# Hybrid encoder layer on eight cores: keys of the last block ahead of seven value tiles, value stores in pairs, ten slots for the own weights

## The diff under test

TensorE computes one value tile of block 2, then all keys of block 3, then the other three value tiles of block 2 and the four of block 3. The input of block 3 is loaded and split right behind that of block 2. Values are stored in pairs of tiles, each pair with a semaphore of its own. The own weights have ten slots instead of eight; the first four lie in the key weights' space and are loaded once the last keys are done. They are split six tiles ahead. The order of the DMA queue is changed to match, and VectorE no longer splits two own weights in front of the own mean. The diff, cut to its core:

```diff
-OWN_SLOTS = 8
-OWN_REUSED = (0, 1, 4, 5, 6, 7, 1, 4)
-OWN_AHEAD = 4
+OWN_SLOTS = 10
+OWN_REUSED = (4, 5, 6, 7, 8, 9)
+OWN_LOADS = 8
+OWN_AHEAD = 6
...
-        OWN_AT = [X0 + 16512, X0 + 16512 + 8 * K, 16 * K, 24 * K] + [X1 + 8 * K * i for i in range(4)]
+        OWN_AT = [8 * K * i for i in range(4)] + [X0 + 16512, X0 + 16512 + 8 * K] + [X1 + 8 * K * i for i in range(4)]
...
-            def store_v(b):
+            def store_v(b, pair):
+                two, kts = slice(2 * pair, 2 * pair + 2), slice(4 * b + 2 * pair, 4 * b + 2 * pair + 2)
                 for n, ready in enumerate((v_hi_ready, v_lo_ready)):
-                    sp.wait_ge(ready, 4 * (b + 1))
-                    sp.dma_start(v_dram[n, :, 4 * b:4 * b + 4], v_part[n][:, :, :].bitcast(FP32)).then_inc(v_stored, 16)
-
-            for b in range(BLOCKS):
+                    sp.wait_ge(ready, 4 * b + 2 * pair + 2)
+                    sp.dma_start(v_dram[n, :, kts], v_part[n][:, two].bitcast(FP32)).then_inc(v_pair_stored[pair], 16)
+
+            for b in range(2):
                 store_k(b)
-                if b + 2 < BLOCKS:
-                    for i in range(PAIRS):
-                        load_x(b + 2, i)
-                if b == BLOCKS - 2:
-
-                    sp.wait_ge(v_done, 4 * (BLOCKS - 1))
-                    sp.dma_start(xo_raw[:, :, :], x_own_t).then_inc(xo_loaded, 16)
-                    for n in range(2):
-                        sp.dma_start(wo_raw[n][:, :, :], w_own[n]).then_inc(wo_loaded[n], 16)
-                if b < BLOCKS - 1:
-                    store_v(b)
+                for i in range(PAIRS):
+                    load_x(b + 2, i)
+                store_v(b, 0)
+                store_v(b, 1)
...
+            store_k(2)
+            store_k(3)
...
             sp.wait_ge(k_done, HEADS * BLOCKS)
-            load_own(2)
-            load_own(3)
-            sp.wait_ge(k_stored, 16 * 4 * BLOCKS)
-            load_k(0)
-            sp.wait_ge(v_done, 4 * BLOCKS)
-            for n in range(4, OWN_SLOTS):
+            for n in range(4):
                 load_own(n)
+            store_v(2, 0)
+            store_v(2, 1)
+            sp.wait_ge(v_done, 4 * (BLOCKS - 1))
+            sp.dma_start(xo_raw[:, :, :], x_own_t).then_inc(xo_loaded, 16)
+            load_own(4)
+            load_own(5)
+            store_v(3, 0)
             sp.wait_ge(bias_stored, 16)
             load_window(0)
-            store_v(BLOCKS - 1)
-            for n in range(OWN_SLOTS, OWN_SLOTS + 4):
+            sp.wait_ge(v_done, 4 * BLOCKS)
+            for n in range(6, OWN_SLOTS):
                 load_own(n)
+            store_v(3, 1)
+            sp.wait_ge(own_done, 2)
+            load_k(0)
+            load_own(10)
+            load_own(11)
             for n, ready in enumerate((q_hi_ready, q_lo_ready)):
...
-            for n in range(OWN_SLOTS + 4, OWN_TILES):
-                load_own(n)
+            load_own(12)
+            load_own(13)
             sp.wait_ge(q_loaded, 16 * 8)
             load_window(1)
+            load_own(14)
+            load_own(15)
             load_k(1)
...
@@ ScalarE
-            for b in range(1, BLOCKS):
-                keep_row(b)
-                split_k(b)
-                for tt in range(4):
-                    v_hi(b, tt)
-                    if b + 1 < BLOCKS:
-                        split_x(b + 1, tt)
-                    elif tt == 0:
-                        own_x_hi()
-                    elif tt == 1:
-                        own_squares()
-                    if b == BLOCKS - 1 and tt:
-                        split_own(tt - 1)
+            keep_row(1)
+            split_k(1)
+            for tt in range(4):
+                v_hi(1, tt)
+                split_x(2, tt)
+            for i in range(PAIRS):
+                split_x(3, i)
+            keep_row(2)
+            split_k(2)
+            v_hi(2, 0)
+            keep_row(3)
+            split_k(3)
+            for tt in range(1, 4):
+                v_hi(2, tt)
+                split_own(tt - 1)
+            split_own(3)
+            for tt in range(4):
+                v_hi(3, tt)
+                if tt == 0:
+                    own_x_hi()
+                    own_squares()
+                elif tt >= 2:
+                    split_own(tt + 2)
...
@@ VectorE
-            for b in range(BLOCKS):
+            for b in (0, 1):
                 if b:
-                    mean_of(b)
-                    split_k(b)
+                    mean_of(1)
+                    split_k(1)
                     for tt in range(4):
-                        v_lo(b, tt)
-                        if b + 1 < BLOCKS:
-                            split_x(b + 1, tt)
-                        else:
-                            own_part(tt)
+                        v_lo(1, tt)
+                        split_x(2, tt)
+                    split_x(3, 0)
+                    split_x(3, 1)
+                    mean_of(2)
+                    split_x(3, 2)
+                    split_x(3, 3)
+                    split_k(2)
+                    v_lo(2, 0)
+                    mean_of(3)
+                    split_k(3)
+                    for tt in range(1, 4):
+                        v_lo(2, tt)
+                        split_own(tt - 1)
+                    split_own(3)
+                    for tt in range(4):
+                        v_lo(3, tt)
+                        own_part(tt)
...
-            split_own(OWN_AHEAD - 1)
-            split_own(OWN_AHEAD)
             dve.wait_ge(own_stat_ready, 1)
...
@@ TensorE
                 spread_of(b)
-                for tt in range(4):
+                for tt in range(4) if b == 1 else range(1) if b == 2 else ():
                     values_of(b, tt)
+            for tt in range(1, 4):
+                values_of(2, tt)
+            for tt in range(4):
+                values_of(3, tt)
```

More of the change, by code:

```diff
@@ L221, in tile_bank @@
         def tile_bank(n):
-            return banks[:, TILE_BANKS[n] if n < OWN_SLOTS else 4 + n % 4]
+            return banks[:, TILE_BANKS[n] if n < len(TILE_BANKS) else 4 + n % 4]
         gain_loaded, const_loaded, rel_loaded = map(sem, ("gain_loaded", "const_loaded", "rel_bias_and_onehot_loaded"))
@@ L229, in build @@
         x_loaded = [sems(f"x_loaded_{i}", PAIRS) for i in range(2)]
-        first_loaded = sems("first_x_and_wk_loaded", KT)
+        first_loaded = sems("first_x_and_wk_loaded_and_v_stored", KT)
         w_rows_loaded = sems("w_v_w_out_and_w_down_loaded", DOWN_SLOTS)
@@ L239, in build @@
             sem, ("k_done", "k_scaled_ready", "k_hi_ready", "k_lo_ready", "k_stored"))
-        v_done, v_hi_ready, v_lo_ready, v_stored = map(sem, ("v_done", "v_hi_ready", "v_lo_ready", "v_stored"))
-        xo_loaded, wo_loaded = sem("xo_loaded"), sems("wo_loaded", OWN_SLOTS)
+        v_done, v_hi_ready, v_lo_ready = map(sem, ("v_done", "v_hi_ready", "v_lo_ready"))
+        v_pair_stored, V_BEFORE = first_loaded[4:6], 32
+        xo_loaded, wo_loaded = sem("xo_loaded"), sems("wo_loaded", OWN_LOADS)
         xo_hi_ready, xo_lo_ready, wo_hi_ready, wo_lo_ready = map(sem, ("xo_hi_ready", "xo_lo_ready", "wo_hi_ready", "wo_lo_ready"))
@@ L335, in _ @@
                     sp.dma_start(bias_dram, bias_sb[:, :]).then_inc(bias_stored, 16)
+            store_k(2)
+            store_k(3)
             def load_own(n):
+                if n >= OWN_LOADS:
+                    sp.wait_ge(wo_hi_ready, n - OWN_LOADS + 1)
                 if own_before(n):
                     sp.wait_ge(own_done, own_before(n)[-1] + 1)
-                sp.dma_start(wo_raw[own_slot(n)][:, :, :], w_own[n]).then_inc(wo_loaded[own_slot(n)], 16)
+                sp.dma_start(wo_raw[own_slot(n)][:, :, :], w_own[n]).then_inc(wo_loaded[n % OWN_LOADS], 16)
             def load_window(h):
@@ L384, in _ @@
                                      q_nat[n][DH * c:DH * c + DH].bitcast(FP32)).then_inc(q_loaded, 16)
-            for n in range(OWN_SLOTS + 4, OWN_TILES):
-                load_own(n)
+            load_own(12)
+            load_own(13)
             sp.wait_ge(q_loaded, 16 * 8)
             load_window(1)
+            load_own(14)
+            load_own(15)
             load_k(1)
-            sp.wait_ge(v_stored, 16 * 2 * BLOCKS)
+            for pair in range(2):
+                sp.wait_ge(v_pair_stored[pair], V_BEFORE + 32 * BLOCKS)
             load_v(0, 0)
@@ L504, in head_root @@
                 nc.gpsimd.tensor_tensor(head_rstd[:, :], head_mean[:, :], neg_half[:, 0:TILES], ALU.pow).then_inc(head_rstd_ready, 1)
-            pool.wait_ge(wo_lo_ready, OWN_SLOTS)
-            for n in range(OWN_SLOTS, OWN_TILES):
+            pool.wait_ge(wo_lo_ready, OWN_LOADS)
+            for n in range(OWN_LOADS, OWN_TILES):
                 pool.wait_ge(wo_hi_ready, n + 1)
@@ L561, in split_own @@
             def split_own(n):
-                act.wait_ge(wo_loaded[own_slot(n)], 16 * (len(own_before(n)) + 1))
```

(23 more changed lines are left out.)

## The computation

```python
u = rms_norm(x, norm_mix_g)                                  # x: (2048, 1024) float32
q, k, v, b, c, h = split(u @ w_in)                           # six parts of 512
att = diff_attention(q, k, v, lam, rel_bias)                 # 4 heads x (2 x 64 query/key, 128 value)
att = rms_norm(att, subln_g) * (1 - lam_init)
conv = b * short_conv(c * h, conv_w)                         # width 3, centred
x = x + concat(att, conv) @ w_out
z = rms_norm(x, norm_ffn_g)
x = x + (silu(z @ w_gate) * (z @ w_up)) @ w_down             # 2816 wide
out = rms_norm(x, final_g)
```

## Baseline

| | us |
|---|---|
| median of 2 runs (lowest, highest) | 596.81 (589.4, 604.22) |
| the profiled execution's own time | 575.55 |
| its span, slowest core (fastest core) | 573.8 (563.3) |
| TensorE matmul busy | 533.8 (93%) |
| VectorE busy | 319.9 (56%) |
| ScalarE busy | 249.6 (43%) |
| GpSimd busy | 145.9 (25%) |
| moved by DMA | 104.46 MB, mean 182 GB/s |

### Its profile

How to read it: one execution, slowest core, us unless ns; L and a number is a source line. 1 busy time by engine, 2 the same in 40 slices (tenths; PEclk the granted TensorE clock), 3 DMA queues, 4 the chain that set the end, 5 groups by cost and what they waited for, 6 DMA issues and landing times.

```text
span 573.8 us, 6773 instructions; the slowest of 8 cores (563.3 to 573.8 us)
## 1 busy us (share of the span) xinstructions
PE 533.8 (93%) x2662; PEld 445.4 (78%) x2662; DVE 319.9 (56%) x417; ACT 249.6 (43%) x354; POOL 145.9 (25%) x112
## 2 busy tenths in 40 slices
PE   6899999999999979499896998999999999999995
PEld 5787788888888879489685886878888888888884
DVE  1968507706704725847986596554564646369221
ACT  4757205305404513243677373555535353357211
POOL 0432302501500300647596585030000000000000
PEclk8999999999999989879899799999999999999999
DMA  7973825354452999939949739606764355565211
GB/s 169 243 204 95 262 88 146 94 199 106 116 220 62 244 278 256 246 118 273 297 148 284 228 94 325 247 1 213 284 232 188 146 174 220 193 240 198 76 37 37
DMA packets 41718, 104.46 MB, mean 182 GB/s; under 512 B 3892, under 2 KB 20276, under 8 KB 36020
## 3 DMA queue, kind: packets, MB, share of 16 engines
q1 hardware_dynamic: 41688, 104.04, 59.1%
HBM read 84.07 MB, written 17.86 MB: 178 GB/s over the span
## 4 chain that ended last, share of the span: by engine, by line
PE 78%; DMA 9%; DVE 5%; issue 3%; ACT 1%; SPq 1%; POOL 1%; POOLq 0%; DVEq 0%; ACTq 0%
PE banks L1442 21%; PE banks L1171 15%; PE banks L1163 15%; PE banks L1467 8%; PE banks L1276 5%; PE banks L1290 4%; PE banks L1315 3%; DMA k_stacked<-k_stacked 3%; PE banks L1340 3%; DMA q_stacked_lo<-q_nat_lo 3%; DMA w_own_raw<-in_w_own 2%; PE banks L1301 2%; DMA wk_raw<-in_w_k 2%; DVE w_out_lo L1006 1%; SPq L383 1%
## 5 line engine op out<-in xcount | busy, mean ns | idle before, releaser
L1442 PE MATMUL banks<-gate_up_hi,z_t_hi 128*128 128x512 f32 x176 | 70.6, 401 | 0.7 <-DVE z_t_lo L1080 0.7
L1442 PE MATMUL banks<-gate_up_hi,z_t_lo 128*128 128x512 f32 x176 | 69.0, 392 | 0.0
L1442 PE MATMUL banks<-gate_up_lo,z_t_hi 128*128 128x512 f32 x176 | 68.8, 391 | 0.0
L1060 DVE TENSOR_TENSOR gate_up_lo<-gate_up_raw,gate_up_hi 128x2048 fp32r<-128x2048 f32 x21 | 48.1, 2292 | 33.4 <-ACT gate_up_hi L722 33.4
L803 DVE SCALAR_TENSOR_TENSOR x_lo<-x_raw,gain,x_hi 128x512 fp32r<-128x512 f32 x32 | 50.3, 1602 | 28.9 <-ACT sq L545 16.5
L1163 PE MATMUL banks<-x_hi,wk_hi 128*128 128x512 f32 x124 | 49.1, 396 | 1.9 <-DVE wk_lo L816 1.9
L1171 PE MATMUL banks<-wv_hi,x_hi 128*128 128x512 f32 x128 | 50.8, 397 | 0.0
L1163 PE MATMUL banks<-x_lo,wk_hi 128*128 128x512 f32 x128 | 50.7, 396 | 0.0
L1163 PE MATMUL banks<-x_hi,wk_lo 128*128 128x512 f32 x128 | 50.4, 394 | 0.0
L1171 PE MATMUL banks<-wv_hi,x_lo 128*128 128x512 f32 x128 | 50.2, 392 | 0.0
L1171 PE MATMUL banks<-wv_lo,x_hi 128*128 128x512 f32 x128 | 50.2, 392 | 0.0
(11 more groups left out here) (164 smaller groups left out, 1229.9 us busy)
## 6 DMA issues: line engine op xcount, KB each, us to landing
gate_up_raw<-in_w_gate_up SPq DMA_DIRECT2D x22, 1024.0 KB, 7.1
w_down_raw<-in_w_down SPq DMA_DIRECT2D x22, 512.0 KB, 4.2
w_own_raw<-in_w_own SPq DMA_DIRECT2D x16, 512.0 KB, 11.3
k_stacked<-k_stacked SPq DMA_DIRECT2D x4, 2048.0 KB, 15.8
x_raw<-in_x_blocks SPq DMA_DIRECT2D x12, 512.0 KB, 8.9
window<-bias_vectors SPq DMA_DIRECT2D x4, 1088.0 KB, 16.0
k_stacked<-k_hi SPq DMA_DIRECT2D x8, 512.0 KB, 5.8
k_stacked<-k_lo SPq DMA_DIRECT2D x8, 512.0 KB, 7.4
```

The lines of the kernel that those rows point to most:

```text
L1060: nc.vector.tensor_tensor(gu[c % 3][1][:, four], gu_raw[c % 3][:, four], gu[c % 3][0][:, four].bitcast(FP32), ALU.subtract).then_inc(gu_lo ...
L1442: last = nc.tensor.matmul(banks[:, idx % 4], z_t[z][:, kt, t * P:(t + 1) * P], gu[c % 3][w][:, kt], start=(kt == 0 and i == 0), stop=(kt = ...
```

## On the chip

Run time went up by 1.8%.

| | before | after |
|---|---|---|
| median of the runs (lowest, highest), us | 585.64 (575.4, 606.24), 10 runs | 590.56 (585.13, 602.0), 11 runs |
| ratio of after to before | | 1.0176, interval [1.0105, 1.0248] |
| last high-by-high value matmul starts, mean of cores 0 to 3, us | 196.5 | 216.9 |
| first score matmul starts, mean of cores 0 to 3, us | 241.9 | 251.9 |
| first gate/up matmul starts, mean of cores 0 to 3, us | 374.6 | 384.7 |

A forecast was written before the change was run, and what follows sets the result against it. TensorE's waits in the own-tile stage (13.6 us), with DMA engines 98% busy, and a lowered clock (4.7 us) gave an 18 us ceiling. Expected 13 us less a 3 us charge, net 10: 586 us, 8 in 10 between 570 and 599.

The forecast's parts named there:

- Up to 198 us TensorE never stops: Before the own-tile stage: keys and values of each block fill TensorE, which stops only in the stage behind.
- the scaling of keys 2: Keys 3 follow a single value tile of 5.4 us that must hide this scaling; 3 us charged against the gain.
- frees the key weights' space some 39 us before the values end instead of 22, so six own weights are split by then: With keys 3 ahead of seven value tiles, earlier space lets six own weights be split before the values end.
- The waits for the own mean and the split own weight: TensorE waits in the own-tile stage, 3.7 us for own row statistics and 2.2 us for a split weight; both should go.
- The wait for the restacked queries: Own-tile stage, 7.7 us, said to depend on bytes: moving 2.1 of 12.3 MB is 8 us; a few us stay.
- 13 us won in the own stage: Expected gain from 198 to 245 us: 8 us from fewer bytes, plus the other two waits and some clock.
- The clock, 0.86 over the 47 us of the stage: Own-tile stage: 14% of TensorE's 33.4 us computing, some 4.7 us, would come back if it did not stop.
- Strongest way to the slow side: VectorE and GpSimd finish the block 3 split late, keys 3 stop over 10 us, query wait unchanged: 606 us.

## Afterwards

### Why the prediction was wrong

The main cause: with keys 3 (the 96 matmuls of the last block's keys) moved ahead of seven value tiles, transfers that the value copies wait for left the DMA queue only in the middle of the value tiles, instead of some 20 us ahead of them. It is not that the DMA engines stand empty for 15 us; on core 3 they do so in both kernels (share 0.00 from 167 to 175 us and nothing issued until 181.4 us before, 0.00 and 0.01 from 152 to 167 us after), while the queue waits for the split keys of block 3, and from 152 to 195 us they move nearly the same, 7.1 and 6.9 MB. But before, the own rows, two own weights and the value store of block 2 had been issued from 152.0 to 155.1 us, ahead of the empty stretch. After, the key store, the own weights, that value store and the own rows are all issued behind it, from 167.6 to 187.1 us, in the middle of the value tiles, whose copies stand in program order behind work on them.

ScalarE stood 13.2 us for an own weight and 4.8 us for the own rows, TensorE then 13.1 us for copied values, and by an estimate 4.8 us more went to the lower clock. The values ended 20.4 us later (from 196.5 to 216.9 us, mean of cores 0 to 3), the own stage gave 10.4 us back, and 10 us stayed: the ratio to before is 1.0176 [1.0105, 1.0248]. With the own weights asked for ahead of the last key store and the own rows loaded early into other space, and nothing else changed, the kernel took 0.9929 [0.9893, 0.9965] of before, some 14 us less than the change, and the values ended at 201.6 us. That shows that the late transfers are the cause. No run put keys 3 back alone; that moving them made the transfers late is read from the queues of the two kernels.

Point by point, as the prediction put it:

- "Up to 198 us TensorE never stops": true of before, and silently carried over to after. This is the step that failed. The only charge for this stretch was 3 us for the scaling of keys 2 behind a single value tile. That wait measured 1.1 us; the 13.1 us came at the value tiles, from transfers that had travelled under keys 3. In the queue of before they are issued just as keys 3 begin at 152 us, and the first use of any of them is at 181.4 us, 26 us after the last was issued. After the change the first own weight was needed at 168 us, before it had been asked for (173.1 us), with value tiles following each other every 5.6 us.
- "frees the key weights' space some 39 us before the values end instead of 22, so six own weights are split by then": the space was free at about 161 us, but the queue asked for the weights at 173.1 us, behind key stores that wait for the last split keys. Free space was taken for an early load. With the weights asked for ahead of that store, at 160.6 us, ScalarE no longer waited for them. On core 3 five own weights, not six, had been taken up by ScalarE when the values ended.
- The waits for the own mean and the split own weight, 3.7 and 2.2 us: both gone, as said.
- The wait for the restacked queries, 7.7 us, of which "a few us stay": 4.7 us stayed on core 3. On the mean of cores 0 to 3 it went only from 5.4 to 4.0 us.
- 13 us won in the own stage: it became 10.4 us shorter on the mean of cores 0 to 3. The rows of core 3, the slowest, made it look larger: its three waits came to 13.6 us, those of cores 0 to 2 to 11.0, 10.0 and 10.8 us. Which part of the change (ten slots, splits further ahead, the new order) won how much was not run.
- The clock, 0.86 over the 47 us of the stage: that is the value of its last 33 us; with 0.92 in the first 14 us the mean is 0.88, and 4.7 us should have read 4.0 us. It changes nothing in the outcome.
- "Strongest way to the slow side": a late split of block 3 in front of keys 3. The slow side came at the value tiles instead. The 590.56 us lie within 570 to 599 us by luck: the forecast started from 596.81 us, the median of two executions, where ten of the same kernel gave 585.64 us. Against that kernel 10 us faster was forecast, and 10 us slower is what the ratio shows.

After each hole TensorE ran slow. On core 3 the value matmul that ended the first wait took 0.79 us and those behind it 0.63 us, where the usual one takes 0.39 us; they started 0.43 us apart instead of 0.23, and the granted clock was 0.50 from 185 to 190 us and 0.74 from 185 to 195 us. The Trainium skill, in "TensorE: Matmul & The Clock Gate", Part 1, says that the array runs at 1.2 GHz after idling and at 2.4 GHz once busy; the trace agrees, with the clock at half after each stop of 6 to 7 us.

### What to carry to other kernels

Before a block of compute is moved, list the transfers that travel under it and who waits for them in program order; the block may be their only cover. Then follow the DMA queue in the planned order and mark where it waits for results. An empty stretch costs nothing by itself (both kernels here have one of 15 us); what counts is which transfers stand behind it, and how soon an engine needs them whose copies TensorE waits for. And freed space is worth only what the queue does with it: look for the wait that stands in front of the load, since a store that waits for results holds up every load behind it.

### What the runs showed of the hardware

The same 1,032 KB load of the own rows took 7.4 us to land on core 3 before, where it was issued after 6 us with no DMA traffic (share 0.00 from 146 to 152 us), and 11.3 us after, where the engines were full (1.02 from 185 to 195 us). The Trainium skill, in "DMA: Bandwidth & Descriptors", section Bandwidth, gives 6.15 us for 1 MB loaded by a DMA issued from GpSimd while the other core of the pair is idle. That figure is the time the engines are busy, while the 7.4 us run from issue to landing with all cores running, and are 1.25 us above it; the 11.3 us show what full engines add.

In the three kernels whose transfers all stayed behind 167 us, one was late each time, and the order only chose which: in the change an own weight and the own rows (ScalarE waits of 13.2 and 4.8 us), with the value copies made first the value store (13.7 us), and with that store also issued ahead of the own weights the own rows (6.0 us on ScalarE, 9.6 us on TensorE).
